# Value projection of a recurrence cut into pieces between the steps of a causal attention, with three score banks

### What does this kernel compute?

```
z = x @ w_in
u_pool, hq, hf, hi, hgate, cq, ckv, kpe, gates = split(z)
o_hg  = hgrn2(hq, hf, hi, state, lb)      # hi is the value of the recurrence: 576 tokens x 512
q     = rms_norm(cq) @ w_uq               # 8 heads
s     = q_lat . ckv + q_pe . kpe          # prompt: causal, in blocks of 128 queries
p     = softmax(s)
o_mla = (p @ ckv) @ w_uv
merged = g_pool * pool(u_pool) + g_hg * o_hg + g_mla * o_mla
```

### What was edited?

- The value projection's 80 products (five chunks of 16) are called pieces and stand in a new helper, `value_pieces`. Twelve come before the attention, 4, 4, 4, 3, 3, 2, 0, 3, 3 in steps 0 to 8, two in each of the steps 9 to 29, none in the last two. The order of the chunks is prompt chunk 0, the samples, prompt chunks 1, 2, 3.
- All chunks go through one bank, `bank[1]`. A chunk's first piece waits until DVE has taken the chunk before.
- That bank is one of the four score banks, so three are left: (6, 5, 0) in turn. Score n + 3 now waits for the exponential of n.
- DVE takes the chunks in steps 0, 6, 13, 21 and 29, between normalise n and stats n + 3. ACT's half of the sample chunk moves from step 2 to step 7, its three copies of `qpe_s` from before the attention into step 3.
- SP's loads 8 and 9 move behind the loads of page 7.
- `smp_score(0)` also waits for the last chunk's copy.

```
+N_SCORES = 3
+VALUE_ORDER = (0, 4, 1, 2, 3)
+VALUE_FIRST = 12
+VALUE_PIECES = (4, 4, 4, 3, 3, 2, 0, 3, 3, 2, 2, 2, 2, 2, 2, ..., 2, 0, 0)
+VALUE_TAKEN = (0, 6, 13, 21, 29)
...
-            return bank[(0, 1, 6, 5)[n % N_ATT_BUFS]]
+            return bank[(6, 5, 0)[n % N_SCORES]]
+        value_bank = bank[1]
...
-                for n in range(N_LOADS_PROJ, N_LOADS_PROJ + 2):
-                    load(l, n)
                 fifth, sixth = page_numbers(5), page_numbers(6)
...
                     load_page(l, 7, j, seventh[j])
+                for n in range(N_LOADS_PROJ, N_LOADS_PROJ + 2):
+                    load(l, n)
...
-                if n >= N_ATT_BUFS:
-                    pe.wait_ge(*att_exp.at(l, n - N_ATT_BUFS + 1))
+                if n >= N_SCORES:
+                    pe.wait_ge(*att_exp.at(l, n - N_SCORES + 1))
...
+            def value_pieces(l, first, count):
+                for piece in range(first, first + count):
+                    i, r = divmod(piece, 2 * KD)
+                    part, k = divmod(r, KD)
+                    m = VALUE_ORDER[i]
+                    rows, both = (P, 1) if m < N_CHUNK else (SAMPLES, 2)
+                    if r == 0 and i:
+                        pe.wait_ge(*taken_at(l, TILE_HI + i - 1))
+                    g = SAMPLES * (k % both)
+                    mm = pe.matmul(value_bank[g:g + rows, part * 256:(part + 1) * 256],
+                                   xT[:, k, m * P:m * P + rows], w_slot[part][:, k * 256:(k + 1) * 256],
+                                   start=(k < both), stop=(k >= KD - both))
+                    if r == 2 * KD - 1:
+                        mm.then_inc(tile_ready.sem, 1)
...
+                pe.wait_ge(*taken_at(l, TILE_QLS))
+                value_pieces(l, 0, VALUE_FIRST)
+                pe.wait_ge(*q_rope.at(l, 2))
+                pe.wait_ge(*k_rope.at(l, 4))
+                pe.wait_ge(*taken_at(l, TILE_KN + N_PAIRS - 1))
+                pe.wait_ge(*taken_at(l, TILE_QLS + 1))
+                for n in range(N_SCORES):
+                    att_score(l, n)
                 for n in range(N_ATT):
-                    if n + N_ATT_BUFS - 1 < N_ATT:
-                        att_score(l, n + N_ATT_BUFS - 1)
+                    value_pieces(l, VALUE_FIRST + sum(VALUE_PIECES[:n]), VALUE_PIECES[n])
+                    if n + N_SCORES < N_ATT:
+                        att_score(l, n + N_SCORES)
                     att_turn(l, n)
...
+                    if n == 3:
+                        act.wait_ge(*q_rope.at(l, 2))
+                        for g in range(1, P // ROPE):
+                            copy(qpe_s[g * ROPE:(g + 1) * ROPE, :, :, :], qpe_s[0:ROPE, :, :, :]
+                                 ).then_inc(qpe_s_ready.sem, 1)
+                    if n == 7:
+                        act.wait_ge(*tile_ready.at(l, TILE_HI + 2))
+                        copy(v_hg[0:SAMPLES, 4, :], value_bank[SAMPLES:P, :]).then_inc(hi_half_taken.sem, 1)
...
                     att_normalise(l, n)
-                    if n + N_ATT_BUFS - 1 < N_ATT:
-                        att_stats(l, n + N_ATT_BUFS - 1)
+                    if n in VALUE_TAKEN:
+                        take_values(VALUE_TAKEN.index(n))
+                    if n + N_SCORES < N_ATT:
+                        att_stats(l, n + N_SCORES)
```

More of the change, by code:

```diff
@@ L982, in smp_score @@
                     pe.wait_ge(*att_exp.at(l, N_ATT - 2))
+                    pe.wait_ge(*taken_at(l, TILE_HI + 4))
                     pe.wait_ge(*att_turned_taken.at(l, N_ATT - 1))
@@ L1541, in _ @@
                     mm.then_inc(tile_ready.sem, 1)
[L1543 to L1563, removed]
-                for tile in (TILE_HI + 3, TILE_HI + 4):
-                    pe.wait_ge(*taken_at(l, tile))
+                for part in range(2):
+                    pe.wait_ge(*w_ready[part].at(l, 16 * 4))
+                pe.wait_ge(*taken_at(l, TILE_QLS))
[6 more added lines that the diff above has]
+                    att_score(l, n)
                 for n in range(N_ATT):
-                    if n + N_ATT_BUFS - 1 < N_ATT:
-                        att_score(l, n + N_ATT_BUFS - 1)
+                    value_pieces(l, VALUE_FIRST + sum(VALUE_PIECES[:n]), VALUE_PIECES[n])
+                    if n + N_SCORES < N_ATT:
+                        att_score(l, n + N_SCORES)
                     att_turn(l, n)
@@ L1821, in _ @@
                              scale=row_mask[rows, x:x + 1]).then_inc(k_rope.sem, 1)
-                act.wait_ge(*q_rope.at(l, 2))
-                for g in range(1, P // ROPE):
-                    copy(qpe_s[g * ROPE:(g + 1) * ROPE, :, :, :], qpe_s[0:ROPE, :, :, :]).then_inc(qpe_s_ready.sem, 1)
                 att_softmax(l, 0)
@@ L2304, in _, with take_values @@
                     dve.tensor_copy(k96[64:P, j, 1, :], slot(TILE_KN + j)[64:P, 0:SEQ]).then_inc(tile_dve.sem, 1)
-                for m in range(5):
-                    rows = min(P, T - m * P)
-                    if m == 4:
-                        for n in range(N_ATT_BUFS - 1):
-                            att_stats(l, n)
-                    dve.wait_ge(*tile_ready.at(l, TILE_HI + m + 1))
-                    if m == 4:
+                def take_values(i):
+                    m = VALUE_ORDER[i]
+                    dve.wait_ge(*tile_ready.at(l, TILE_HI + i + 1))
+                    if m == N_CHUNK:
                         dve.wait_ge(*hi_half_taken.at(l, 1))
-                        dve.tensor_tensor(v_hg[0:rows, m, :], slot(TILE_HI + m)[0:rows, 0:512], v_hg[0:rows, m, :],
+                        dve.tensor_tensor(v_hg[0:SAMPLES, m, :], value_bank[0:SAMPLES, :], v_hg[0:SAMPLES, m, :],
                                           ALU.add).then_inc(tile_dve.sem, 1)
                     else:
-                        dve.tensor_copy(v_hg[0:rows, m, :], slot(TILE_HI + m)[0:rows, 0:512]).then_inc(tile_dve.sem, 1)
+                        dve.tensor_copy(v_hg[:, m, :], value_bank).then_inc(tile_dve.sem, 1)
+                for n in range(N_SCORES):
+                    att_stats(l, n)
                 for n in range(N_ATT):
                     att_normalise(l, n)
-                    if n + N_ATT_BUFS - 1 < N_ATT:
-                        att_stats(l, n + N_ATT_BUFS - 1)
+                    if n in VALUE_TAKEN:
+                        take_values(VALUE_TAKEN.index(n))
+                    if n + N_SCORES < N_ATT:
+                        att_stats(l, n + N_SCORES)
                     if n >= 10 and n % (2 * N_CHUNK) == 2:
```

4 lines of the change are left out of this document (1 added, 3 removed).

### What does the profiler show before the change?

The page is one execution under the profiler, slowest core; times in us unless marked ns, Lnnn a source line. Parts: engine busy times, 40 slices in busy tenths (PEclk is TensorE's granted clock), DMA queues, the critical chain, the costliest instruction groups (busy, mean ns, idle before and its releaser), DMA issues.

```text
span 2259.3 us, 37087 instructions
## 1 busy us (share of the span) xinstructions
PE 2189.4 (97%) x11824; PEld 1685.7 (75%) x11824; DVE 1202.8 (53%) x2152; ACT 524.1 (23%) x1112; POOL 1035.6 (46%) x1152
## 2 busy tenths in 40 slices
PE   8999999999999999999899999999999999999996
PEld 6775777777777777777676757777777777777775
DVE  2635665333578666661237346743335776666513
ACT  1434353111132001100134343531111410001002
POOL 3000056667665666633330001465676466666251
PEclk9999999999999999999999999999999999999998
DMA  5322113222132222222132221132221322222211
GB/s 208 106 82 66 43 63 114 85 77 81 48 126 75 74 76 88 72 72 77 38 134 88 79 62 42 64 133 72 79 85 56 126 75 74 74 74 71 95 52 42
DMA packets 51616, 183.54 MB, mean 81 GB/s; under 512 B 7234, under 2 KB 27970, under 8 KB 37762
## 3 DMA queue, kind: packets, MB, share of 16 engines
q1 hardware_dynamic: 50882, 178.49, 23.1%
q10 hardware_dynamic: 576, 3.06, 0.3%
HBM read 172.35 MB, written 9.18 MB: 80 GB/s over the span
## 4 chain that ended last, share of the span: by engine, by line
PE 91%; DVE 3%; issue 2%; ACT 1%; POOL 1%; SPq 1%; DMA 1%; DVEq 0%; ACTq 0%
PE ps L1269 25%; PE ps L1151 24%; PE ps L1311 16%; PE ps L910 9%; PE ps L1559 3%; PE ps L942 1%; PE ps L1477 1%; PE ps L1341 1%; PE ps L963 1%; PE ps L951 1%; PE ps L931 1%; PE ps L1091 1%; PE ps L995 1%; PE ps L1463 1%; PE ps L1069 1%
## 5 line engine op out<-in xcount | busy, mean ns | idle before, releaser
L1269 PE MATMUL ps<-lq,mreg 128*128 128x288 f32 x1008 | 251.3, 406 | 0.0
L1269 PEld LDWEIGHTS ps<-lq,mreg 128*128 128x128 f32 x1008 | 191.5, 190 | 52.9
L1669 ACT ACTIVATE r<-ps 128x288 f32<-128x288 f32 (+7 forms) x264 | 112.8, 431 | 477.1 <-PE ps L1151 256.5
L910 PE MATMUL ps<-xT,wring 128*128 128x288 f32 (+2 forms) x704 | 171.9, 406 | 1.4 <-DVE o_mla L2364 1.4
L1269 PE MATMUL ps<-xT,wring 128*128 128x288 f32 x672 | 169.8, 406 | 0.0
L910 PEld LDWEIGHTS ps<-xT,wring 128*128 128x128 f32 x704 | 133.6, 190 | 38.4 <-issue 1.7
L1269 PEld LDWEIGHTS ps<-xT,wring 128*128 128x128 f32 x672 | 127.7, 190 | 35.3
L1151 PE MATMUL ps<-r,kbuf 128*128 128x288 f32 x576 | 143.6, 406 | 0.0
L1151 PEld LDWEIGHTS ps<-r,kbuf 128*128 128x128 f32 x576 | 109.4, 190 | 30.2
L1999 ACT ACTIVATE r<-r 128x592 f32<-128x592 f32 x44 | 30.7, 697 | 427.6 <-DVE r L2669 427.6
L2859 POOL TENSOR_TENSOR kbuf<-o_mla 128x288 f32<-128x288 f32 x42 | 33.3, 792 | 205.8 <-DVE o_mla L2633 205.8
(11 more groups left out here) (457 smaller groups left out, 4614.7 us busy)
## 6 DMA issues: line engine op xcount, KB each, us to landing
wring<-w_stream SPq DMA_DIRECT2D x100, 1024.0 KB, 4.9
side<-w_stream SPq DMA_DIRECT2D x18, 704.0 KB, 4.6
r<-pages_in SPq DMA_DIRECT2D x80, 128.0 KB, 2.2
vbuf<-w_stream SPq DMA_DIRECT2D x12, 512.0 KB, 3.9
r<-w_stream SPq DMA_DIRECT2D x12, 512.0 KB, 3.6
wring<-w_stream SPq DMA_DIRECT2D x8, 704.0 KB, 4.1
r<-w_stream SPq DMA_DIRECT2D x6, 704.0 KB, 4.2
mreg<-pages_in SPq DMA_DIRECT2D x32, 128.0 KB, 2.0
```

The costliest lines, as they stand in the source:

```text
L910: mm = pe.matmul(out[0:w.shape[-1], a * 512:a * 512 + hi - lo], w, x[:, lo:hi], start=(k == 0), stop=(k == len(pairs) - 1))
L1269: mm = pe.matmul(up_sum[name], ws[:, k * P:(k + 1) * P], xs[:, k, :], start=(k == 0), stop=(k == HK - 1))
L1669: return act.activation(out, in_, func, **more)
```

### How long did it take before?

| | |
|---|---|
| median of 3 runs | 2261.05 us (2261.05 to 2264.02) |
| span of the profiled execution | 2259.3 us |
| PE busy | 2189.4 us, 97% of the span |
| PE's share of the chain that ended last | 91% |
| DVE, ACT, POOL busy | 53%, 23%, 46% |
| granted TensorE clock, mean | 0.994 |
| value projection and prompt attention, layer 1 | 122.10 to 207.65 us |
| the same, layer 2 | 1242.08 to 1327.64 us |

### Did it help?

Change in run time: -0.56%.

The changed kernel takes 2248.38 us (2247.66 to 2249.36, four runs) against 2261.05 us (2260.45 to 2264.02, four runs) for the kernel before. The ratio is 0.9944, with a 95% interval of 0.9932 to 0.9956: 12.7 us less, where the prediction said 11.9.

What follows compares the result with a forecast made beforehand. PE, busy 97% of the span, was taken as the bound, losing 7.3 us a layer to waits. 7.3 + 0.7 - 1.5 - 0.6 = 5.9 us a layer, 11.8 in all, gave 2249.2 us; range 2246 to 2252.

Steps and rivals of the forecast that it cites:

- 79 to 80: Sign that the prediction is right: us from first value product to first sample score, instead of 85.55.
- Start, 0.7 us: Ahead of the attention: first value product starts at about 121.4 instead of 122.10, gaining 0.7 us; no wait counted after twelve pieces.
- The waits of 0.57, 0.71 and 1.14 us: PE's losses at attention transposes awaiting DVE's normalised row, three of 0.57, three of 0.71, 1.14 at the end; pieces fill them.
- The wait for DVE's copies ahead of the attention (1.66 us): Between value projection and attention, PE waits for DVE's copy; 1.66 us a layer lost, taken as gone.
- Samples, -1.5 us: Sample chunk in small groups: four new changes of array shape at 0.39 us; 1.5 us a layer added, bounds 0 and 2.0.
- The end, 0.54 us net: Last attention steps: two pieces in step 29 stand against 1.14 us; 0.6 us left, 0.3 of it from DVE's copy.
- The short waits, 0.7 us: Eight shorter waits in the attention, about 0.1 us each, 0.7 us a layer in sum, taken as filled.
- Banks and moved work, 0: One chunk bank, three score banks, moved ACT copies and SP loads: counted as costing nothing, loads with some 20 us slack.
- new waits take half: Rival, chance 0.15: DVE's copies delay normalisations and half the short waits stay; 2.5 to 3 us a layer lost, 2254 to 2255.
- Slower: Rival, chance 0.07: each of 28 groups of pieces costs as much as a shape change, 0.39 us; 3.5 us slower a layer, 2268.
- More comes back: Rival, chance 0.10: pieces hide the shape-change drain or small groups pay none; up to 3 us a layer more, 2243.

Runs made afterwards that it cites:

- the run with even groups: Changed kernel with sample pieces in groups of 4, 4, 2, 4, 2 over steps 1 to 5, not 4, 4, 3, 3, 2; stretch 80.72 and 80.74 us against 81.16.
- the run with the last copy later: Kernel with samples in two groups (steps 6 and 8), DVE's copy of the last chunk moved from step 29 to 31; 2247.3 us, 0.9927 of the kernel before.

### Why was the prediction right, term by term?

The forecast was 5.9 us a layer; 6.3 came. The mechanism is the one named, and the run with six steps without pieces shows it. The total is as near as it is partly by luck, since misses of both signs cancel. From the first value product to the first sample score it is now 79.95 us. The prediction named 79 to 80 as a sign, but its own sum gives about 80.3 there, since the gain at the start lies ahead of that product. The terms:

- *Start, 0.7 us:* the gain is 0.69, but 0.28 of it is lost behind the twelve pieces, where the prediction counted no wait. The first piece starts 1.21 us after the rotary products' first row (119.87 to 121.08), where it was 1.90 (120.20 to 122.10). In the changed kernel, PE and ACT:

```profile
121.08 5.45 PE L986 MATMUL ps<-wring,xT 128*128 128x256 f32 x24
126.49 0.48 PE L949 MATMUL ps<-r 128*128 128x128 f32 x2
126.81 0.39 PE L950 MATMUL ps<-const 128*128 128x128 f32 x2
```

```profile
121.50 4.66 ACT L1681 ACTIVATE r<-side,const 64x1024 f32<-64x1024 f32 x4
```

The pieces are worth 5.23 us, to 126.31; the score starts 0.18 us later and takes 0.32 us for 0.22. With all pieces in one block, where ACT's copies are long done, the same passage loses 0.03 us. So it is probably a wait for ACT's rotary copies, whose row ends at 126.16; the rows don't name what PE waited for.
- *The waits of 0.57, 0.71 and 1.14 us:* filled, as the runs with and without pieces there show. The wait for DVE's copies ahead of the attention (1.66 us) is gone from the list of PE's waits. A small one stands in its place, at the first sample group:

```profile
130.52 0.27 PE L958 MATMUL ps<-const,r 128*128 128x128 f32 x1
130.81 1.08 PE L986 MATMUL ps<-wring,xT 128*64 128x256 f32 x8
```

```profile
130.06 0.69 DVE L2327 COPY vbuf<-ps 128x512 f32<-128x512 f32 x1 [0.79 <-PE ps L986]
```

The first sample piece starts at 130.81, just behind the end of DVE's copy of the first chunk (130.75), and 0.18 us are lost. With the samples in two groups, full-array pieces stand at this place and lose the same 0.18, so it is the copy and not the shape.
- *Samples, -1.5 us:* measured by rows about -1.7. A trip costs 0.33 us, not 0.39 (0.10 in, 0.14 out, 0.10 behind, at 132.79, 133.00 and 134.01). Four trips are 1.3; two odd groups add 0.42, which the prediction didn't have. The two misses cancel in part.
- *The end, 0.54 us net* (1.14 filled, 0.6 left): 4.31 before less 3.75 now (4.62 without two pieces) is 0.56. DVE's copy was put at 0.3 us of it; taking it away gave 0.33.
- *The short waits, 0.7 us:* the eight waits themselves were sized right: 0.69 us by the rows of the kernel before (0.05 to 0.14 each). But what the other terms leave of 6.29 is 6.29 - (0.69 - 0.28) - 1.66 - 3.84 - 0.56 + 1.7 = 1.5 us, so 0.8 us more came back. The prediction read 0.15 us going into the values as a price of the shape. In the changed kernel the same step costs 0.09 (160.52), and in the kernel before it costs 0.09 too where the transposes had not waited (0.31 us for 0.22 from 160.99 to 161.30). With six steps without pieces 0.15 is back only where they wait. So some 0.06 us at each of 12 entries, and at two scores that follow transposes that waited, were part of the wait: 0.8 us a layer. Why transposes that waited take 0.06 us longer isn't shown.
- *Banks and moved work, 0:* right for the attention, not for the start of layer 2. Three banks cost 0.05 us a layer by themselves, although the tightest exponential has less room than the prediction read: step 3's ends at 158.51 (158.04 + 0.47), 1.4 us ahead of the score of step 6 at 159.91. At the three later changes of chunk PE loses nothing. On SP the loads 8 and 9 went out earlier than predicted. The key rows start 23.0 us ahead of the attention's end (178.04 to 201.03), not 17 to 18. The prediction took their start at 196.25 for the end of the 24th score, but that score's mask ends at 190.01 (189.62 + 0.39). Before and now they start 9.1 us behind the issue of pages 5 and 6 (187.13 to 196.25, 168.91 to 178.04), and these pages go out earlier now. The timeline of SP in the changed kernel (start, duration of issue, line, count):

```profile
178.04 17.91 SPq L770 DMA_DIRECT2D r<-kpe_in  x32
...
201.76 0.87 SPq L736 DMA_DIRECT2D wring<-w_stream  x2
```

Loads 8 and 9, the last row, were issued 0.7 us after the attention's end and are used at 237.47 us, 36 us later. The prediction had them out 7 us after the end. That part of the term is nothing either way. What the prediction missed is the 1.0 us at the start of layer 2, which comes with the moved loads in one run and stays without the move in another; it looked only at when these loads land, and not at the rest of SP's program.

Of the rivals, "new waits take half" falls: beyond the end's, the one wait of PE for a copy of DVE's is that at the first sample piece, under 0.2 us. "Slower" (there are 29 groups, not 28) needed 0.26 us for each group of full-array pieces; the rows show nothing behind transposes and the 0.10 us that moved over from the score behind values. "More comes back" falls too: the trips are paid, and the exits' 0.10 us stay. What did come back beyond the forecast, 0.06 us at the entries, was part of the waits, which this rival didn't name. The Trainium skill, in TensorEngine Tiling (Array Packing), section Key Properties, says that a change of the tiling mode drains the engine. The rows agree: where 64-column pieces stand behind the 64-column values, as at 137.41 in the run with even groups (0.27 us for four instructions, 0.22 of work), the 0.15 us on the way out of the values isn't paid there, while the same pieces behind transposes pay 0.33 us a trip.

### What carries over to other kernels?

Where PE waits a few tenths of a microsecond for another engine at every step, look for independent products elsewhere in the program and put them between the steps, in all the steps that wait: pieces in the neighbouring step left the wait as it was. Then a shared bank costs little, 0.2 us a layer here, although the same bank costs 4.6 us when the pieces stand in a block. Keep pieces that use half the array in even numbers and beside work of their own shape, and leave no step without a piece.

### What did the runs show of the hardware?

Outside the stretch, runs of the same code differ by up to 5 us (2083 to 2088 us in the spans here), and part of that is PE's clock. In the run with the last copy later, the stretch of the sample attention, the first 5 us of the pooling input's 192 products, and the rest of them (columns as above; the granted clock is the third number from the end):

```profile
1312.81:1349.29 36.48, 31.61 (x329) 18.94 (x325) 12.92 (x22) 9.72 (x22) 0.30 (x1) 1.00 0.27 94
1349.29:1354.29 5.00, 5.00 (x15) 4.13 (x16) 4.36 (x21) 0.00 (x0) 0.73 (x1) 0.66 0.00 0
1354.29:1397.80 43.51, 43.51 (x179) 33.80 (x178) 29.13 (x85) 17.33 (x38) 5.97 (x13) 1.00 0.14 49
```

In the first 5 us the granted clock is 0.66: part of them passed at the lower level, 1.2 GHz, although PE was busy without a gap. Ahead of that it had been busy 31.61 of 36.48 us, in the sample attention, at a clock of 1.00. The 192 products took 48.51 us there and 46.82 in the changed kernel: 1.7 of the 3.7 us by which this run's span less both stretches exceeds that of the samples in two groups. A like fall stands in the recurrence of layer 2 in every profile read for it, at places that differ. In the kernel before and in the changed one:

```profile
1464.00:1468.00 4.00, 4.00 (x124) 3.56 (x124) 2.98 (x11) 0.98 (x5) 3.92 (x2) 0.57 0.02 4
```

```profile
1440.00:1444.00 4.00, 3.72 (x66) 3.32 (x67) 3.57 (x13) 3.96 (x12) 0.00 (x0) 0.57 0.00 0
```

Before, it fell on steps in which PE had no waits, and the time was lost. In the changed kernel it fell some steps earlier, and within 9 us waits that PE had at these steps anyway had taken it up: it was 1.2 us behind the kernel before at 1444.84 us, level at 1451.30, and 1.3 us ahead at 1453.87, when the other had its slow steps. From the samples' first score of layer 2 to the end it is 931.7 us before and 930.1 now. Kernels that carry the change lie at both values (931.5 with the samples in eight groups, 930.2 with them in two), so the change alone doesn't make these 1.5 us. An experiment worth a microsecond is therefore read here from the stretch that it changes, start to start, and not from the time of the whole.
